# Six split-weight places instead of four in the expert loop of a mixture-of-experts encoder layer

### What does this kernel compute?

```python
def expert_block(xb, e):                       # the rows routed to expert e
    gu = xb @ w_gu[e] + b_gu[e]                # 1024 x 2048
    x_glu = jnp.minimum(gu[:, :D_FF], 7.0)
    x_lin = jnp.clip(gu[:, D_FF:], -7.0, 7.0)
    act = x_glu * jax.nn.sigmoid(1.702 * x_glu) * (x_lin + 1)
    return act @ w_down[e] + b_down[e]         # 1024 x 1024
out = segment_sum(ys * row_gate, row_token)    # back to the tokens
x = x + out;  return rms_norm(x, final_norm_g)
```

### Which lines change?

`DEPTH = 6` places for the split weights: `whi4`, `wlo4`, `whi5`, `wlo5` join the old four, and the MoE copies, subtracts and products index by `DEPTH`. To make room, `sig` shares `glu`'s memory and `hid` shares `lin`'s, and several small tiles move. The programs of ScalarE and VectorE run six units ahead of TensorE in place of four, with every gate and row copy re-placed; the residual rows are stored earlier; the output gain is loaded at the end; and the third expert's select follows all slot writes.

```diff
+DEPTH = 6
+        whi4, whi5 = at("whi4", 160, [P, UW], F32R), at("whi5", 128, [P, UW], F32R)
+        wlo4, wlo5 = at("wlo4", 168, [P, UW], F32R), at("wlo5", 120, [P, UW], F32R)
+        his = [whi[:, 0, :], whi[:, 1, :], whi[:, 2, :], whi[:, 3, :], whi4[:, :], whi5[:, :]]
+        los = [wlo[:, 0, :], wlo[:, 1, :], wlo[:, 2, :], wlo[:, 3, :], wlo4[:, :], wlo5[:, :]]
...
-        sig = at("sig", 112, [CAP, D])
-        hid = at("hid", 120, [CAP, D])
+        sig = glu
+        hid = lin
...  GpSimd
             for n in range(TT * TOPK):
-                if n == TT * TOPK // 2:
-                    pool.wait_ge(order_ready, 1)
-                    third_expert = expert_at(2)
-                    select(sel_gu, third_expert, sel_gu_ready, gu_biased, 2)
                 g.indirect_dma_start(
                     out=slot_table, ...
+            pool.wait_ge(order_ready, 1)
+            third_expert = expert_at(2)
             pool.wait_ge(table_filled, 16 * TT * TOPK)
             pool.dma_start(slots...
+            select(sel_gu, third_expert, sel_gu_ready, gu_biased, 2)
...
             light_turn(E - 1)
+            pool.wait_ge(unit_used, 12 * (E - 1) + MAIN + KT)
+            pool.dma_start(gain_out...).then_inc(gain_out_in, 16)
...  ScalarE
+            def store_residual(t):
+                act.dma_start(moe_rows[t * P:(t + 1) * P, :], X[:, t, :]).then_inc(rows_filled, 16)
...
-                s.activation(whi[:, m % RING, :], raws[m % RAWS], ACT.Copy).then_inc(hi_done, 1)
+                s.activation(his[m % DEPTH], raws[m % RAWS], ACT.Copy).then_inc(hi_done, 1)
...
+            act.wait_ge(rows_filled, 16 * (TT + 2))
+            hi(4, moe_landed(4), None)
             x_part(1)
+            hi(5, moe_landed(5), None)
...
-                hi(j + 8, ..., 12 * i + (MAIN + j - RING + 1))
+                hi(j + 8, ..., 12 * i + (MAIN + j - DEPTH + 1))
...
             def light_turn(i, lights, last=False, first=False):
-                for j in range(4, 12):
-                    if j == 7 and not first:
+                for j in range(6, 14):
+                    if j == 9 and not first:
                         weigh_light(i - 1, lights - 1)
...
                     if j == 11:
                         lower_rows(12 * i + (MAIN + 8))
                     hi_unit(i, j)
                 gate(i + 1, SLOTS_L)
                 x_part(i + 2)
...  VectorE
-                v_.tensor_tensor(wlo[:, m % RING, :], raws[m % RAWS], whi[:, m % RING, :].bitcast(F32),
+                v_.tensor_tensor(los[m % DEPTH], raws[m % RAWS], his[m % DEPTH].bitcast(F32),
...
             lo(8, U + 9)
+            gate(1, U + 8, between=lambda: x_part(2))
             link(v_.tensor_reduce(orderf[:, :], cmp[:, :, :], AX.X, ALU.add))
             v_.tensor_copy(order[:, :], orderf[:, :]).then_inc(order_ready, 1)
-            gate(1, U + 8, between=lambda: x_part(2))
...
             def light_turn(i, lights, last=False):
-                for j in range(4, 12):
-                    if j == 7:
+                for j in range(6, 13):
+                    if j == 9:
                         a_part(i + 0)
                     lo_unit(i, j)
                 gate_light(i + 1, lights)
                 x_part(i + 2)
-                for j in range(12, 16):
+                for j in range(13, 16 if last else 18):
...  TensorE
-                    slot = k % RING
+                    slot = (at_slot + k) % DEPTH
```

More of the change, by code:

```diff
@@ L237, in build @@
         gain_ffn = at("gain_ffn", 128, [P, D])
-        gain_out = at("gain_out", 132, [P, D])
+        gain_out = at("gain_out", 196, [P, D])
         xg = at("xg", 96, [CAP, D])
@@ L243, in build @@
         glu = at("glu", 108, [CAP, D])
-        sig = at("sig", 112, [CAP, D])
-        lin = at("lin", 116, [CAP, D])
-        hid = at("hid", 120, [CAP, D])
-        ahi = at("ahi", 124, [P, KT, P], F32R)
+        sig = glu
+        lin = at("lin", 112, [CAP, D])
+        hid = lin
+        ahi = at("ahi", 116, [P, KT, P], F32R)
         alo = at("alo", 136, [P, KT, P], F32R)
@@ L295, in build @@
         low = at("low", 144, [P, 2 * D], F32R)
-        cmp = at("cmp", 108, [P, E, E])
+        cmp = at("cmp", 140, [P, E, E])
         dest = at("dest", 183.25, [P, TT * TOPK], I32)
@@ L342, in build @@
         iota_s = at("iota_s", 150, [P, CAP])
-        first_sel = at("first_sel", 116, [P, FIRST, TT, CAP])
+        first_sel = at("first_sel", 108, [P, FIRST, TT, CAP])
         brt = at("brt", 149, [P, E])
@@ L370, in build @@
             sem(n) for n in ("vecs_in", "lam_in", "rel_in", "first_in", "poolw_in", "mem_in", "x_again", "wr_in"))
-        gains_in, braw_in = sem("gains_in"), sem("braw_in")
+        gains_in, braw_in, gain_out_in = sem("gains_in"), sem("braw_in"), sem("gain_out_in")
         const_step, const_ready = sem("const_step"), sem("const_ready")
@@ L626, in _ @@
             pool.dma_start(gain_ffn[:, :], A["norm_ffn_g"][0:1, :].broadcast_to([P, D])).then_inc(gains_in, 16)
-            pool.dma_start(gain_out[:, :], A["final_norm_g"].rearrange("(a d) -> a d", a=1).broadcast_to([P, D])
-                           ).then_inc(gains_in, 16)
             pool.wait_ge(bias3_ready, 1)
@@ L806, in _ @@
             light_turn(E - 1)
+            pool.wait_ge(unit_used, 12 * (E - 1) + MAIN + KT)
+            pool.dma_start(gain_out[:, :], A["final_norm_g"].rearrange("(a d) -> a d", a=1).broadcast_to([P, D])
+                           ).then_inc(gain_out_in, 16)
             add_rows(E - 2, E - 1, 16 * (E - 2))
@@ L1078, in _ @@
             store_hf(1)
+            store_residual(0)
+            store_residual(1)
             turned_x(0)
@@ L1083, in _ @@
             store_hf(2)
+            store_residual(2)
             prep_to(DENSE_UNITS + RING)
             square_ffn(3)
+            store_residual(3)
             turned_x(2)
@@ L1098, in hi @@
                 act.wait_ge(raw_landed[m % RAWS], raw_value)
-                act.wait_ge(unit_used, used_value)
-                s.activation(whi[:, m % RING, :], raws[m % RAWS], ACT.Copy).then_inc(hi_done, 1)
+                if used_value is not None:
+                    act.wait_ge(unit_used, used_value)
+                s.activation(his[m % DEPTH], raws[m % RAWS], ACT.Copy).then_inc(hi_done, 1)
             def gate(i1, n=CAP):
@@ L1154, in _ @@
             U = DENSE_UNITS
+            act.wait_ge(rows_filled, 16 * (TT + 2))
+            hi(4, moe_landed(4), None)
             x_part(1)
-            for j in range(4, 12):
-                if j == 11:
+            hi(5, moe_landed(5), None)
+            for j in range(6, 14):
+                if j == 12:
                     act.wait_ge(unit_used, U + 8)
@@ L1161, in _ @@
                     gate(1)
-                hi(j, moe_landed(j), U + j - RING + 1)
-                if j < 4 + TT:
-                    act.dma_start(moe_rows[(j - 4) * P:(j - 3) * P, :], X[:, j - 4, :]).then_inc(rows_filled, 16)
+                hi(j, moe_landed(j), U + j - DEPTH + 1)
             def hi_unit(i, j):
-                hi(j + 8, 32 * i + (moe_landed(j + 8) - 32), 12 * i + (MAIN + j - RING + 1))
+                hi(j + 8, 32 * i + (moe_landed(j + 8) - 32), 12 * i + (MAIN + j - DEPTH + 1))
             def heavy_after_heavy(i, next_part):
-                for j in range(4, 12):
-                    if j == 7:
+                for j in range(6, 14):
+                    if j == 9:
                         a_part(i + 0)
@@ L1175, in heavy_after_heavy @@
                 next_part(i + 2)
-                for j in range(12, 16):
+                for j in range(14, 18):
                     hi_unit(i, j)
@@ L1190, in light_turn @@
                 x_part(i + 2)
-                for j in range(12, 16):
-                    if last and j == 13:
+                for j in range(14, 16 if last else 18):
+                    if last and j == 15:
                         a_part_light(i + 1)
                     hi_unit(i, j)
-                    if last and j == 13:
+                    if last and j == 15:
                         weigh(i + 0, 12 * i + (MAIN + 12))
@@ L1225, in _ @@
                     for j in range(8):
-                        hi(j, 32 * n + moe_landed(12 * E + j), 12 * n + (TAIL + 12 * E + j - RING + 1))
+                        hi(j, 32 * n + moe_landed(12 * E + j), 12 * n + (TAIL + 12 * E + j - DEPTH + 1))
                     gate(n + (E + 1))
@@ L1500, in _ @@
                              ALU.mult).then_inc(wr_scaled, 1)
-            dve.wait_ge(gains_in, 48)
+            dve.wait_ge(gains_in, 32)
             def add_x(t):
@@ L1641, in _ @@
                                          op1=ALU.add))
+            dve.wait_ge(hf_stored, 16 * TT)
             link(v_.tensor_tensor(cmp[:, :, :], key[:, :].unsqueeze(1).broadcast_to([P, E, E]),
@@ L1722, in _ @@
             lo(8, U + 9)
+            gate(1, U + 8, between=lambda: x_part(2))
             link(v_.tensor_reduce(orderf[:, :], cmp[:, :, :], AX.X, ALU.add))
```

(44 more changed lines are left out.)

### What did one profiled run look like?

How to read it: one execution, slowest core, us unless ns; L and a number is a source line. 1 busy time by engine, 2 the same in 40 slices (tenths; PEclk the granted TensorE clock), 3 DMA queues, 4 the chain that set the end, 5 groups by cost and what they waited for, 6 DMA issues and landing times.

```text
span 1781.5 us, 22355 instructions
## 1 busy us (share of the span) xinstructions
PE 1663.4 (93%) x7739; PEld 1297.8 (73%) x7739; DVE 1346.8 (76%) x1184; ACT 1117.4 (63%) x1030; POOL 380.1 (21%) x480
## 2 busy tenths in 40 slices
PE   6999999999989889999999999999999999999993
PEld 5877768889866677877777777777777777777772
DVE  5445563336343669999999999999999999999993
ACT  4134554234233236777888888888888878878873
POOL 5002231000000126321221221221221221221222
PEclk9999999999999989999999999999999999999996
DMA  9221212324521239999999999999999999999993
GB/s 322 96 95 60 83 60 103 105 95 143 180 82 48 96 113 356 348 391 385 395 397 394 395 396 397 394 398 391 393 401 389 394 399 393 390 402 394 389 398 111
DMA packets 110114, 497.60 MB, mean 279 GB/s; under 512 B 9365, under 2 KB 9434, under 8 KB 77194
## 3 DMA queue, kind: packets, MB, share of 16 engines
q1 hardware_dynamic: 98752, 459.30, 65.8%
q0 software_dynamic: 9824, 32.54, 7.1%
q10 hardware_dynamic: 1482, 5.01, 0.7%
HBM read 476.44 MB, written 20.38 MB: 279 GB/s over the span
## 4 chain that ended last, share of the span: by engine, by line
PE 66%; DVE 16%; issue 8%; ACT 6%; DMA 3%; POOL 0%; SPq 0%; DVEq 0%; ACTq 0%; POOLq 0%
PE ps L2256 19%; DVE wlo L1534 12%; PE ps L2279 9%; PE ps L1804 7%; PE ps L1806 7%; PE ps L1805 7%; ACT whi L1101 3%; PE ps L2203 2%; PE ps L1927 2%; PE ps L1929 2%; PE ps L1931 2%; DMA raw<-in_w_gu 1%; PE ps L1954 1%; DVE glu L1568 1%; PE ps L1995 1%
## 5 line engine op out<-in xcount | busy, mean ns | idle before, releaser
L1534 DVE TENSOR_TENSOR wlo<-raw,whi 128x2048 fp32r<-128x2048 f32 x380 | 849.9, 2285 | 53.3 <-ACT whi L1101 52.6
L1101 ACT ACTIVATE whi<-raw 128x2048 fp32r<-128x2048 f32 x380 | 710.1, 1910 | 83.8 <-PE ps L2256 78.3
L1260 DVE TENSOR_TENSOR wlo<-raw,whi 128x2048 fp32r<-128x2048 f32 x52 | 119.9, 2327 | 145.7 <-ACT whi L842 145.7
L2203 PE MATMUL ps<-whi,xhl 128*128 128x512 f32 x480 | 140.1, 414 | 36.2 <-DVE wlo L1534 33.4
L2256 PE MATMUL ps<-whi,xhi 128*128 128x512 f32 x544 | 152.7, 403 | 0.5 <-DVE xlo L1539 0.3
L2256 PE MATMUL ps<-wlo,xhi 128*128 128x512 f32 x544 | 147.3, 393 | 0.0
L2256 PE MATMUL ps<-whi,xlo 128*128 128x512 f32 x544 | 146.5, 391 | 0.0
L2203 PEld LDWEIGHTS ps<-whi,xhl 128*128 128x128 f32 x480 | 84.0, 189 | 81.8 <-DVE wlo L1534 65.2
L842 ACT ACTIVATE whi<-raw 128x2048 fp32r<-128x2048 f32 x52 | 98.1, 1918 | 70.7 <-DVE branch L1411 30.2
L2203 PE MATMUL ps<-wlo,xhl 128*128 128x512 f32 x480 | 130.1, 393 | 0.0
L699 POOL TENSOR_TENSOR mark<-ident 1x1 f32<-1x1 f32 x32 | 38.2, 1195 | 389.9 <-ACT ybuf L1151 222.7
(11 more groups left out here) (383 smaller groups left out, 2989.3 us busy)
## 6 DMA issues: line engine op xcount, KB each, us to landing
raw<-in_w_gu SPq DMA_DIRECT2D x256, 1024.0 KB, 9.1
raw<-in_w_down SPq DMA_DIRECT2D x128, 1024.0 KB, 8.6
raw<-in_w_in SPq DMA_DIRECT2D x14, 1024.0 KB, 9.6
raw<-in_w_gate SPq DMA_DIRECT2D x8, 1024.0 KB, 5.0
raw<-in_w_xkv SPq DMA_DIRECT2D x8, 1024.0 KB, 5.1
raw<-in_w_attn_up SPq DMA_DIRECT2D x4, 1024.0 KB, 5.1
raw<-in_w_out SPq DMA_DIRECT2D x4, 1024.0 KB, 5.7
raw<-in_w_xq SPq DMA_DIRECT2D x4, 1024.0 KB, 6.8
```

What stands on the lines that cost most here:

```text
L1101: s.activation(whi[:, m % RING, :], raws[m % RAWS], ACT.Copy).then_inc(hi_done, 1)
L1260: v_.tensor_tensor(wlo[:, u % RING, :], raw[:, u % RING, :], whi[:, u % RING, :].bitcast(F32), ALU.subtract).then_inc(lo_done, 1)
L1534: v_.tensor_tensor(wlo[:, m % RING, :], raws[m % RAWS], whi[:, m % RING, :].bitcast(F32), ALU.subtract).then_inc(lo_done, 1)
L2203: mm = t_.matmul(ps[:, n, :], xhl[:, k, :], w[:, slot, n * 512:(n + 1) * 512], start=False, stop=False)
```

### How long did it take before?

| | |
|---|---|
| median of three runs | 1786.53 us (1785.16 to 1789.23) |
| profiled execution | 1783.29 us, span 1781.5 us |
| mean granted TensorE clock | 0.978 |
| busy: TensorE, VectorE, ScalarE, GpSimd | 93%, 76%, 63%, 21% |
| memory read, written | 476.44 MB, 20.38 MB |

### What did the forecast say?

It took four split places to bind the expert loop, TensorE falling behind in heavy turns. From 1786.5 us it took 27 for the loop and 1.5 for the start, giving 1758 us, range 1740 to 1780.

### Faster or slower?

About level: a run takes 0.41% less time than it did.

The changed kernel takes 1778.58 us (median of 7 runs, 1776.32 to 1781.6) against 1786.53 us: ratio 0.9959, interval 0.9947 to 0.9970. The gain is 8 us, where 28 were forecast. The profiled execution took 1777.29 us, span 1775.6.

What follows compares the result with a forecast made beforehand.

Steps and rivals of the forecast that it cites:

- Four places bind, and memory does not, in the kernel before.: Expert loop, 800 to 1720 us: copies wait 53.3 us for TensorE to free a split place, 2.1 us for loads.
- Six places take away TensorE's lag.: Expert loop: copies run two units further ahead, absorbing the heavy turn's lag; at most 46.1 us go.
- The memory rate rises far enough that 27 of VectorE's 46 idle us in the loop go.: Expert loop: saving all 46 us needs 416 GB/s against a mean of 395; 27 us, some 60 per cent, counted.
- The other ground for room above the mean: Expert loop: after each gate few loads are outstanding, given beside 10 us stretches that reach 423 GB/s; no separate size.
- The fallback that was named: Loop keeps its time, ScalarE waiting for loads at 395 GB/s; late select costs some 4 us: 1791 us; slower 0.07.
- Its second half: At the third expert: the late third select, at 8.68 us, holds back its products by some 4 us.
- The moved select has slack and the start is worth 1 to 2 us.: At the start: earlier first gate, and 8.68 us select moved out of slot writes, which have slack; 1 to 2 us.
- The late load of the output gain is off the path.: Output gain loaded late: claimed to lie off the path, like the earlier residual stores; no time counted.

### Why was the prediction wrong on the size?

The direction was right: faster, by 8 us and not by 28. The main cause of the measured outcome is that the expert loop with six places is held by the memory queues at about 397 GB/s. The copies' 53 us of waiting for TensorE became 79 us of waiting for weight loads, so a pair of turns (one light, one heavy expert) only went from 67.05 to 66.7 us. With a quarter of each load left out the six-place kernel took 1747.88 us; with that same quarter left out the four-place kernel took 1784.87 us, its old time.

- *Four places bind, and memory does not, in the kernel before.* Right. The four-place kernel with less to load did not become faster, and its waits stayed at 53.5 us for TensorE.
- *Six places take away TensorE's lag.* Right. That wait fell from 53.3 to 2.9 us, and with loads out of the way the two extra places bring the kernel from 1784.87 to 1747.88 us.
- *The memory rate rises far enough that 27 of VectorE's 46 idle us in the loop go.* This step failed. It took the mean of 395 GB/s for demand and single stretches of 10 us at 423 GB/s for room above it. Saving 27 us needed 395 x 920 / 893 = 407 GB/s; the loop got 397. VectorE's idle time behind ScalarE went from 46.1 to 41.2 us, the 13 pairs of the steady loop gave 4.7 us, and the turns just ahead of them 3.7. The other ground for room above the mean, that few loads are outstanding after each gate, was read from windows that do not show it. That the queues were close to full could be read from two things together: a DMA busy share of 1.01 or 1.02 in each 100 us from 900 to 1700, and a rate that stayed at 394 to 396 GB/s there while both TensorE and VectorE went through phases. After the change, a load landed after 11.5 us instead of 8.9 at nearly the same rate. With VectorE's subtract cut to a quarter, so that buffers came back sooner, the rate was still 396 GB/s and the time 1776.15 us. The peaks stood between slower stretches: in the kernel before, the window with 423 GB/s was followed by one with 369 (us, busy us per engine, PEclk, DMA share, GB/s):

```profile
1170.00:1180.00 10.00, 8.54 (x35) 6.26 (x36) 10.00 (x6) 9.95 (x7) 0.00 (x0) 1.00 0.99 369
```

- *The fallback that was named*, full queues with ScalarE waiting for loads, is what happened in the loop. Its second half, that the late select would hold back the third expert, did not: the third expert's select on GpSimd ran at 717.91 us for 1.39 us, well before the products that need it, at about 730.
- *The moved select has slack and the start is worth 1 to 2 us.* Mis-sized. The select was read at its old length of 8.68 us, beside a VectorE that pauses. With six places and the old start (the select amid the slot writes, the first gate behind the order's reduction) the kernel took 1788.8 us, 10.2 us over the whole change: the select then lasted 29.36 us and held up the slot writes and the row weights. With four places, moving the select behind the slot writes gave 1785.81 us, no change. So six places with the old start come out slightly slower than the kernel before (ratio 1.0011, interval 1.0002 to 1.0021), and the moved select lets the loop's few us through. The start itself gained nothing in the profiles: the first heavy gate came 1.1 us earlier than in the kernel before, the third 0.6 us later.
- *The late load of the output gain is off the path.* Open. The stretch from the last heavy gate to the end is 1.9 us longer, and that load, half a megabyte, is issued at 1719.11 us among the last weight loads. With the same late load, that stretch took 80.3 us with a quarter of each weight load left out and 79.9 with the subtract cut to a quarter, against 80.8 before; so the late load does not cost 1.9 us in every case. Taking it out was not tried.

The Trainium skill, page "DMA: Bandwidth & Descriptors", section "Measured", lists 341 GB/s for transfers of 1 MB and 425 for 16 MB on a core alone, issued from GpSimd. The 1 MB loads of this trace are issued from SyncE, several in flight, and sustain a figure between the two: 397 GB/s with the row gathers and adds among them.

### What carries over to other kernels?

When a wait for buffers is removed, ask what rate the next supplier must reach, and take that supplier's limit from its mean over whole periods and from how landing time grows, not from its best 10 us. A kernel may show hardly any wait for memory (here 2.1 of 920 us) and yet be within 1% of its limit (395 against 397 GB/s); a run with less to load, on both versions, tells whether the buffers or the memory hold each. Small GpSimd copies ahead of something urgent should be placed by how they run beside a VectorE without pauses, since better pipelining can bring longer unbroken rows of VectorE work: the select's 8.68 us became 29.36 us here.

### What did the runs show of the hardware that was not expected?

A GpSimd copy of 96 x 96 bf16 elements can be held up for as long as VectorE runs subtracts back to back. It took 1.39 us in the changed kernel. With six places and the old start it took 29.36 us, behind an uninterrupted row of VectorE operations from 699.38 to 728.88 us; it ended as VectorE turned to an operation that reads PSUM alone. In the kernel before the copy ran from 696.29 to 704.97 us, and VectorE's gap was here:

```profile
695.96 8.88 DVE L1534 TENSOR_TENSOR wlo<-raw,whi 128x2048 fp32r<-128x2048 f32 x4
705.19 2.29 DVE L1534 TENSOR_TENSOR wlo<-raw,whi 128x2048 fp32r<-128x2048 f32 x1 [0.35 <-ACT whi L1101]
```

The four subtracts end at 704.84 us, and the copy is done 0.13 us later. In the loop the same shows in a tiny GpSimd addition, from 830 to 1690 us (busy us, mean ns): the kernel before, after, and six places with the subtract cut to a quarter:

```profile
L699 POOL TENSOR_TENSOR mark<-ident 1x1 f32<-1x1 f32 x26 | 33.7, 1295 | 336.3 <-ACT ybuf L1151 201.6 <-ACT ybuf L1143 134.8
```

```profile
L701 POOL TENSOR_TENSOR mark<-ident 1x1 f32<-1x1 f32 x26 | 144.7, 5566 | 328.8 <-ACT ybuf L1156 174.5 <-ACT ybuf L1164 154.3
```

```profile
L701 POOL TENSOR_TENSOR mark<-ident 1x1 f32<-1x1 f32 x26 | 4.8, 183 | 476.8 <-ACT ybuf L1164 270.8 <-ACT ybuf L1156 206.0
```

One element takes 183 ns on average beside a VectorE busy for 39 us of each 100. Before and after, VectorE is equally busy (94.6 and 94.8% of the 13 pairs), but from 800 to 1720 us its subtract waits 97 times for a copy before and 65 times after; the addition takes 1295 and 5566 ns. That the number and place of these gaps, and not the busy share, make the difference is the likely reading; it was not tested apart.

The Trainium skill, page "SBUF — State Buffer", section "SBUF: two separate sides", says that VectorE with two SBUF inputs and a GpSimd operation that reads SBUF exclude each other, and that the one that comes second "fully blocks". The traces agree, and here the block outlasts many VectorE operations in a row: 13 subtracts and one smaller operation while the copy took 29.36 us.
